# Merging paged sample attention with the even layer's output projection, all page loads begun by GpSimd

### What does this kernel compute?

```python
z = einsum('bqhd,bkhd->bhqk', q, k) / sqrt(64) + bias          # 8 heads of 64
mask = k_pos < q_pos
log_keep = where(mask, log_sigmoid(-z), 0)
suffix = cumsum(log_keep, axis=3, reverse=True) - log_keep
a = where(mask, exp(log_sigmoid(z) + suffix), 0)
o = einsum('bhqk,bkhd->bqhd', a, v)
...
k_all = concat([cache_k[page_table], k_new]); v_all = concat([cache_v[page_table], v_new])
mix = concat([pool_y, o]) * silu(gate)
y = h + mix @ w_out_even                                       # 1024 x 1024
```

### What does the change do?

Stages S and C become one stage, again called C, in which TensorE's program runs through 68 positions: 4 ahead of the first tile (beside the loads and splits of `w_out`), then 4 in each of the 16 prompt tiles. In each position of a tile TensorE does a quarter of the tile's projection (12 matmuls), and after it a piece of sample work. In positions -4 to 27 it turns one group of pages (one key page of each of 4 sequences) and scores the group before it; in positions 29 to 60 it multiplies one group of 4 value pages. The scan is cut into five pieces, one per position. The sample tile's projection comes after all others. With it:

- the scores go over q in the outer loop and over the four sequences in the inner one, so that successive matmuls go to different sets of 32 PSUM rows;
- one ring of 8 page buffers (`pg`) serves keys and values. All 256 pages are loaded by GpSimd, 4 in each position, two groups ahead of their use; each load waits until the page in its buffer has been read. GpSimd also does the norms' inverse roots, in the same in-order program;
- turned mix and turned norm share the two banks `p_t`: `turn_mix(t)` waits until ScalarE has copied tile t-3's turned norm;
- `o_all` is gone: stage B copies into a small `o_sb`, SyncE stores 16 halves of 256 KB in DRAM (`oT_even`), and stage C loads 256 KB back for each tile. SyncE's chunk loads in stage B are put behind these stores' waits, and the stage ends only when the last store has landed;
- `h1` takes the place of `x` as well: x of tile t+1 is loaded there after the store of tile t-1's h1;
- stage C's constants are loaded by ScalarE's queue, the loops are written out.

```diff
@@ stage_b, SyncE and VectorE
-            for pr in range(1, PAIRS):
+            for pr in range(PAIRS):
                 for c in range(CHUNKS):
-                    chunk(pr, c)
+                    half = pr * CHUNKS + c
+                    if half < 2:
+                        chunk(1, half)
+                    sp.wait_ge(s_o, half + 1)
+                    sp.dma_start(io["oT_even"][:, pr, c * CW_:(c + 1) * CW_], o_sb[:, half % 2, :]).then_inc(s_oo[half % 2], 16)
+                    if c == CHUNKS - 1 and pr + 1 < PAIRS:
+                        chunk(pr + 1, 2)
+                        chunk(pr + 1, 3)
...
+            for i in range(2):
+                sp.wait_ge(s_oo[i], 16 * (PAIRS * CHUNKS // 2))
...
-                    dve.tensor_copy(o_all[:, pr, (t + 1 - KB) * P:(t + 1) * P],
-                                    p_o[(pr * CHUNKS + t // KB) % 2][:, :]).then_inc(s_o, 1)
+                    half = pr * CHUNKS + t // KB
+                    if half >= 2:
+                        dve.wait_ge(s_oo[half % 2], 16 * (half // 2))
+                    dve.tensor_copy(o_sb[:, half % 2, :], p_o[half % 2][:, :]).then_inc(s_o, 1)
@@ stage_c, the page loads
+        def page_read(eng, n):
+            if n < KG * GB:
+                eng.wait_ge(s_tr, use_of["k", n // GB, n % GB] + 1)
+            else:
+                eng.wait_ge(s_av, n - KG * GB + 1 + (1 if n >= (KG + NPG) * GB else 0))
+
+        def load_page(eng, n):
...
+            if n >= RING:
+                page_read(eng, n - RING)
+            at = (g * GB + bb) * NPG + j
+            phys = eng.value_load(table[0:1, at:at + 1], min_val=0, max_val=n_phys - 1)
+            eng.dma_start(pg[:, n % RING, :], io[cache][0, bass.ds(phys, 1), :, :, :].rearrange("o p h d -> p (o h d)")).then_inc(
+                s_page[n % RING], 16)
@@ stage_c, SyncE
+            for pos in positions:
...
+                if pos >= 0 and pos % 4 == 0 and t + 2 <= NT:
+                    if t + 1 < NT:
+                        sp.wait_ge(s_mlo, 2 * t + 2)
+                    sp.wait_ge(s_mt, t + 1)
+                    load_mix(t + 2)
+                if pos >= 0 and pos % 4 == 3:
+                    store_h1(t)
+                    if t >= 1:
+                        store_xT(t - 1)
+                        if t + 1 <= NT:
+                            next_x(t - 1)
@@ stage_c, TensorE
+            def score(grp):
...
+                for q in range(4):
+                    for bb in range(GB):
+                        mm = pe.matmul(p_z[NS * bb:NS * bb + NS, j % 4 * P:(j % 4 + 1) * P], qz[:, g, bb, q, :],
+                                       kpT[:, grp % 2, bb, q, :], start=(q == 0), stop=(q == 3), skip_group_check=True)
...
+            for t in range(NT):
+                if t < NT - 1:
+                    turn_mix(t + 1)
+                for i in range(4):
+                    project(t, i // 2, range(KC // 2 * (i % 2), KC // 2 * (i % 2 + 1)))
+                    sample_work(4 * t + i)
+                if t > 0:
+                    turn_xn(t - 1)
...
+            turn_mix(NT)
+            for n in range(2):
+                project(NT, n, range(KC))
@@ stage_c, GpSimd
+            for pos in positions:
+                t = pos // 4
+                if group_after(pos) is not None:
+                    load_group(pool, group_after(pos))
+                if pos >= 0 and pos % 4 == 3:
+                    norm(t)
...
+            norm(NT)
```

More of the change, by code:

```diff
@@ L912, in stage_s @@
[L912 to L948, removed]
@@ new lines, in stage_c, with k_group, v_group, scored @@
+        positions = range(-PRE, 4 * NT)
+        def k_group(pos):
+            return pos + PRE if pos + PRE < KG else None
+        def v_group(pos):
+            n = pos + PRE - KG - 1
+            return n if 0 <= n < KG else None
+        def scored(pos):
+            n = pos + PRE - 1
+            return n if 0 <= n < KG else None
+        def chain(pos):
+            for g in range(GROUPS):
+                c = pos + PRE - (g + 1) * NPG - 1
+                if 0 <= c < NCH:
+                    return g, c
+            return None
@@ new lines, in stage_c, with uses_at @@
+        uses = []
+        for pos in positions:
+            if k_group(pos) is not None:
+                uses += [("k", k_group(pos), bb) for bb in range(GB)]
+            if chain(pos - 1) is not None:
+                uses.append(("a",) + chain(pos - 1))
+        use_of = {name: n for n, name in enumerate(uses)}
+        def uses_at(pos):
+            out = []
+            if k_group(pos) is not None:
+                out += [("k", k_group(pos), bb) for bb in range(GB)]
+            if chain(pos - 1) is not None:
+                out.append(("a",) + chain(pos - 1))
+            return out
@@ L1197, in _, with turn_mix @@
         def _(pe):
-            def split(out, l_hi, l_lo, r_hi, r_lo, first, last):
-                pe.matmul(out, l_hi, r_hi, start=first, stop=False)
-                pe.matmul(out, l_hi, r_lo, start=False, stop=False)
-                return pe.matmul(out, l_lo, r_hi, start=False, stop=last)
-            def post(t):
+            def turn_mix(t):
+                pe.wait_ge(s_mix_in[t % 2], 16 * (t // 2 + 1))
+                if t > 0:
+                    pe.wait_ge(s_mlo, 2 * t)
+                if t == NT:
+                    pe.wait_ge(s_xr, 2 * (NT - 1))
+                elif t >= 3:
+                    pe.wait_ge(s_xr, 2 * (t - 2))
+                for k in range(KC):
+                    mm = pe.transpose(p_t[k // 4][:, k % 4 * P:(k % 4 + 1) * P], mix[:, t % 2, k * P:(k + 1) * P], ident[:, :])
+                mm.then_inc(s_mt, 1)
@@ new lines, in sample_work @@
+            def sample_work(pos):
+                names = uses_at(pos)
+                for name in names[0:2]:
+                    turn_bank(name)
+                if scored(pos) is not None:
+                    score(scored(pos))
+                if v_group(pos) is not None:
+                    sum_values(v_group(pos))
+                for name in names[2:]:
+                    turn_bank(name)
+            pe.wait_ge(s_in, 16 * len(loads))
+            pe.matmul(p_o[:, 0:1], row_head[0:H0, :], bias_h[:, :], start=True, stop=True).then_inc(s_bias, 1)
@@ new lines, in _ @@
+            turn_mix(0)
+            for pos in range(-PRE, 0):
+                sample_work(pos)
+            for t in range(NT):
[4 more added lines that the diff above has]
+                    sample_work(4 * t + i)
+                if t > 0:
+                    turn_xn(t - 1)
+            pe.wait_ge(s_own, GROUPS)
+            for pr in range(H0 // 2):
+                for g in range(GROUPS):
+                    mm = pe.matmul(p_z[:, pr * NS:(pr + 1) * NS], own[:, g, pr * P:(pr + 1) * P],
+                                   to_token[:, g * NS:(g + 1) * NS], start=(g == 0), stop=(g == GROUPS - 1))
@@ L1242, in _ @@
+            mm.then_inc(s_tok, 1)
+            turn_mix(NT)
+            for n in range(2):
+                project(NT, n, range(KC))
+            turn_xn(NT - 1)
+            turn_xn(NT)
         @block.scalar
         def _(act):
-            def post(t):
+            load_all(act, s_in, loads)
+            act.wait_ge(s_bias, 1)
+            act.activation(bias[:, 0:1], p_o[:, 0:1], ACT.Copy).then_inc(s_b2, 1)
+            act.activation(bias[:, 1:2], p_o[:, 0:1], ACT.Copy, scale=-1.0).then_inc(s_b2, 1)
@@ L1259, in body, with norm @@
[L1259 to L1269 removed]
+            def norm(t):
@@ new lines, in _ @@
+            for t in range(NT):
+                if t < NT - 1:
+                    m_lo(t + 1)
+                for i in range(4):
+                    sample_work(4 * t + i)
+                    if i == 1:
+                        residual(t, 0)
+                residual(t, 1)
+            dve.wait_ge(s_tok, 1)
+            dve.tensor_copy(o_new[:, :, 0:NS], p_z[:, 0:H0 // 2 * NS].rearrange("p (q n) -> p q n", n=NS)).then_inc(s_out, 1)
+            dve.wait_ge(s_out, 1)
+            m_lo(NT)
```

648 lines of the change are left out of this document (336 added, 312 removed).

### What does the profiler show before the change?

One profiled execution on the slowest core, in us unless ns is written; L12 is line 12 of the kernel. 1 busy time (PEld: TensorE's weight loads), 2 busy tenths in 40 slices (PEclk: granted clock), 3 DMA queues, 4 the chain that ended last, 5 costly groups with the idle time before them and its releaser, 6 DMA issues. The chain is left out here.

```text
span 3578.1 us, 56273 instructions
## 1 busy us (share of the span) xinstructions
PE 3209.0 (90%) x20296; PEld 2750.2 (77%) x20296; DVE 1566.3 (44%) x2396; ACT 1249.2 (35%) x2919; POOL 898.1 (25%) x1226
## 2 busy tenths in 40 slices
PE   7999699959999896968979999999966999995799
PEld 5888488848878672727869999999946999994487
DVE  2111233448888721213226555553115677664322
ACT  3212222239999720213323111111124556551100
POOL 0000023326666512110000000000016667653000
PEclk9999799979999998988989999999977999996799
DMA  4111333362231156564443222222114444433343
GB/s 133 56 50 37 116 100 114 107 163 62 46 72 37 31 166 219 163 213 159 161 156 108 66 64 69 72 72 87 64 59 107 123 122 122 118 93 78 119 141 122
DMA packets 374315, 372.73 MB, mean 104 GB/s; under 512 B 81799, under 2 KB 292112, under 8 KB 370003
## 3 DMA queue, kind: packets, MB, share of 16 engines
q1 hardware_dynamic: 362591, 335.01, 31.7%
q0 software_dynamic: 10240, 33.56, 2.9%
q10 hardware_dynamic: 1296, 1.71, 0.2%
HBM read 257.65 MB, written 112.74 MB: 104 GB/s over the span
## 5 line engine op out<-in xcount | busy, mean ns | idle before, releaser
L1578 PE MATMUL D_ps_y<-D_xT_hi,D_w_hi 128*128 128x416 f32 x1280 | 453.0, 354 | 9.4 <-DVE D_xT_lo L1714 9.4
L1579 PE MATMUL D_ps_y<-D_xT_lo,D_w_hi 128*128 128x416 f32 x1280 | 449.1, 351 | 0.0
L1580 PE MATMUL D_ps_y<-D_xT_hi,D_w_lo 128*128 128x416 f32 x1280 | 448.8, 351 | 0.0
L816 DVE TENSOR_TENSOR_SCAN B_left<-B_ps_z,B_left,B_one 128x512 f32<-128x512 f32 (+3 forms) x272 | 289.7, 1110 | 19.4 <-ACT B_ps_z L777 17.2
L859 POOL TENSOR_TENSOR B_a<-B_take,B_left 128x512 f32<-128x512 f32 (+3 forms) x272 | 256.1, 959 | 140.8 <-PE B_ps_a L729 81.6
L1578 PEld LDWEIGHTS D_ps_y<-D_xT_hi,D_w_hi 128*128 128x128 f32 x1280 | 240.6, 188 | 12.0 <-issue 9.5
L1580 PEld LDWEIGHTS D_ps_y<-D_xT_hi,D_w_lo 128*128 128x128 f32 x1280 | 240.7, 188 | 3.1
L1579 PEld LDWEIGHTS D_ps_y<-D_xT_lo,D_w_hi 128*128 128x128 f32 x1280 | 241.3, 189 | 2.0
L775 ACT ACTIVATE B_take<-B_ps_z,B_bias 128x512 f32<-128x512 f32 (+3 forms) x320 | 209.2, 654 | 25.1 <-PE B_ps_z L719 18.2
L714 PE MATMUL B_ps_z<-B_qk 128*128 128x128 f32 (+3 forms) x928 | 192.0, 339 | 26.9 <-DVE B_bias L802 26.1
L777 ACT ACTIVATE B_ps_z<-B_ps_z,B_bias 128x512 f32<-128x512 f32 (+3 forms) x320 | 201.6, 630 | 0.0
(11 more groups left out here) (392 smaller groups left out, 6838.7 us busy)
## 6 DMA issues: line engine op xcount, KB each, us to landing
scratch_strips<-D_out SPq DMA_DIRECT2D x32, 1040.0 KB, 4.7
scratch_turned<-Q_turned SPq DMA_DIRECT2D x17, 1024.0 KB, 5.9
S_kp<-in_cache_k SPq DMA_DIRECT2D x64, 256.0 KB, 2.8
S_kp<-in_cache_k POOLq DMA_DIRECT2D x64, 256.0 KB, 2.9
S_vp<-in_cache_v SPq DMA_DIRECT2D x64, 256.0 KB, 4.5
S_vp<-in_cache_v POOLq DMA_DIRECT2D x64, 256.0 KB, 4.5
D_w_raw<-in_w_in_odd SPq DMA_DIRECT2D x32, 512.0 KB, 5.9
B_qk<-scratch_turned SPq DMA_DIRECT2D x30, 384.0 KB, 10.5
```

Source lines behind the costliest of these rows:

```text
L816: dve.tensor_tensor_scan(buf[:, hh, at:at + w][:, ::-1], p_z[n % Z][:, 0:w][:, ::-1], one[:, 0:1].to_broadcast([P, w]), buf[:, hh, at + w: ...
L1578: pe.matmul(dst, w_hi[:, slot, k, :], xT_hi[:, k, cols], start=(k == 0), stop=False)
L1579: pe.matmul(dst, w_hi[:, slot, k, :], xT_lo[:, k, cols], start=False, stop=False)
L1580: mm = pe.matmul(dst, w_lo[:, slot, k, :], xT_hi[:, k, cols], start=False, stop=(k == KC - 1))
```

### How long did it take before?

| | us |
|---|---|
| median of 3 runs | 3580.77 |
| lowest, highest | 3580.74, 3580.97 |
| the profiled execution, its time | 3579.74 |
| the profiled execution, its span from first to last instruction | 3578.1 |
| TensorE busy, VectorE busy, ScalarE busy, GpSimd busy | 3209.0, 1566.3, 1249.2, 898.1 |

### Did it help?

New time over old: 0.9575, so faster.

The changed kernel takes 3428.95 us (median of 4 runs, 3425.46 to 3434.49) against 3580.87 for the kernel before: ratio 0.9575, 95% interval 0.9558 to 0.9592. Forecast were 3420 us and a range of 3380 to 3490. The profiled execution took 3425.46 us, its span is 3423.8.

A forecast was written before the change was run, and what follows sets the result against it. TensorE was to bound key tiles, the page loop value tiles. Terms 2.5 + 41 + 192 + 180 + 14.4 + 33 = 463 us against 623.6, 161 less: 3579.7 - 161 = 3419, forecast 3420 us, range 3380 to 3490.

The forecast's parts named there:

- start and four positions: Merged stage until tile 0's projection begins: 41 us (bounds 33 and 50), about half of 21 us of page transfers hidden.
- tiles 0 to 6: Seven tiles with key pages, set by TensorE: 27.4 us each (26.4 and 35.8 with scores at the bounds), 192 us.
- positions 28 to 63: Eight tiles' worth with value pages at 22.5 us, 180 us, plus four positions without pages, 14.4 us.
- tail: Sample tile alone at the stage's end: 8 us of TensorE idle, 12 for its projection, 13 after it; 33 us.
- lower bound: Key positions: 32 scoring instructions for a group of four pages take at least 0.86 us, at most 3.2; 1.1 taken.
- page loop: Value tiles: issue 4.6, landing 4.5, multiplying 0.9 and waking, 10.4 us for two positions, 20.8 a tile.
- The stall for ScalarE: Each tile, before `turn_mix`: TensorE waits 1.5 us until ScalarE has made two copies from the shared banks.
- A: Key positions: scores gain nothing from the new order, 2.1 us more in each of 28, +59, 3479 us; chance 8%.
- B: Memory is the limit: pages land after 8 us, value tiles 28 us, key tiles 30, 3482 us; chance 15%.
- C: All limits overlap cleanly: value tiles 20.3 us, key tiles 26.4, start 36, 3390 us; chance 14%.
- D: GpSimd is held up writing page loads: a loss from 2.12 us a load, 3677 us at 2.5; chance 3%.
- E: The change is not what it says; the prediction found in the diff that it is; no chance given.

The follow-up runs named there:

- run 9: Changed kernel with the three slowest constant loads (new keys, new values) moved from ScalarE's to SyncE's queue: 3434.42 us, ratio 0.9583.
- run 10: The same move of three constant loads, on the version with 12 page buffers, odd pages by SyncE and mix turned later: 3386.10 us, 0.9446.
- run 6: Changed kernel with each page load bringing only half the columns (128 KB for 256 KB): 3417.61 us, ratio 0.9530.
- run 4: Changed kernel with pages 1 and 3 of each group loaded by SyncE instead of GpSimd: 3415.58 us, ratio 0.9531.
- run 11: Changed kernel with 12 page buffers and odd pages loaded by SyncE, mix turned as before: 3403.19 us, ratio 0.9492.
- run 1: Changed kernel with the scores' order undone (sequence in the outer loop, q in the inner): 3463.76 us, ratio 0.9667.
- run 7: Changed kernel without the 128 value page loads, stale key pages multiplied instead: 3406.67 us, ratio 0.9501.
- run 2: Changed kernel with a ring of 12 page buffers instead of 8: 3416.63 us, ratio 0.9534.
- run 12: Changed kernel with 12 page buffers and the mix turned later, all pages loaded by GpSimd: 3401.72 us, ratio 0.9494.
- Run 5: Changed kernel with the next tile's mix turned after a tile's first position instead of before it: 3421.58 us, ratio 0.9551.
- run 8: Changed kernel with 12 page buffers, odd pages loaded by SyncE and the mix turned later: 3387.10 us, ratio 0.9449.
- Run 3: Changed kernel with a small memset and a wait for it ahead of each GpSimd page load: 3560.83 us, ratio 0.9927.

### Why was the prediction right, and where it was not?

| term | predicted | measured |
|---|---|---|
| end of stage B | 2.5 | 2.2 |
| start and four positions | 41 | 44.4 |
| tiles 0 to 6 | 192 | 191.8 |
| positions 28 to 63 | 194.4 | 196.8 |
| tail | 33 | 32.5 |
| sum | 463 | 467.7 |

The boundaries after are the first DMA at 1239.12, `turn_mix(1)` at 1283.48, that of tile 7 at 1475.3, the samples' own work at 1672.1, and 1704.61. The end of B: from the last copy to the next stage's first DMA 3.76 us, 1.53 before. The profiled time was forecast at 3419 and came to 3425.5: 4.7 us are this table's, 1.5 lie in a stage B that ended later. In the tail the pieces were 6.4 us without a matmul of the projection, 12.8 for it and 13.3 behind it, for 8, 12 and 13: a right sum, from errors that cancel.

**Start: the only term off by over 3 us.** I let half of the page transfers hide beside the splitting of w_out. But nothing could start: in S the first matmul came 8.0 us after the first DMA, here 16.0.
```profile
1255.16 0.58 PE L1215 MATMUL C_ps_o<-C_bias_h,C_row_head 8*128 8x1 f32 x2 [19.85 <-DMA C_to_token<-in_consts]
```
Runs 9 and 10 rule out the order in ScalarE's queue, and run 6 points at the DMA engines, 0.97 busy meanwhile: with half of the page bytes the first matmul came after 12.8 us and tile 0 after 39.2. The term that I had mis-sized is the share of the page transfers that hides. Whether it helps to begin the constants ahead of the pages was not tried.

**Key tiles: right sum from errors that cancel.** Scores took 0.81 us, below even my lower bound of 0.86 and not 1.1, which is 0.29 less in each of four positions; the position took 5.72 for 6.04 and the plain tile 26.1 for 27.4. Against that I left out two terms: six tiles took 163.0 where six times 26.0 make 156. Turning the first group's weights and scoring the new keys make the third and fourth of the six intervals between h1 stores 30.7 and 26.9 us. The last, 28.2, is something else. GpSimd makes the inverse root of a norm behind page loads in its in-order program; ScalarE waits for it, is late with the split of the mix, VectorE is late behind ScalarE, and TensorE waits for VectorE's copy of a turned page (timelines of GpSimd, ScalarE and PE):
```profile
1450.60 0.56 POOL L1448 TENSOR_TENSOR C_rstd<-C_ms,C_half 128x1 f32<-128x1 f32 x1
```
```profile
1451.25 1.15 ACT L1267 ACTIVATE C_xn<-C_h,C_rstd 128x1024 f32<-128x1024 f32 x1 [3.23 <-POOL C_rstd L1448]
```
```profile
1454.94 1.09 PE L1149 MATMUL C_ps_k<-C_ident,C_pg 128*128 128x128 f32 x8 [2.06 <-DVE C_kpT L1363]
```
In runs 4 and 11, where GpSimd has half of the loads, this interval takes 26.0 us. Apart from it, run 1 shows that TensorE is the limit. The Trainium skill (TensorE: Matmul & The Clock Gate, Part 3 on packing) has 2.38 times for three column sets, with 512 columns; here, with 128 columns, four sets did 32 instructions in the time that one set took for 8, 3.9 times, and the measurement decides. Against the old order inside this kernel (run 1, 2.19 us) it is 2.7 times.

**Value tiles: right size, wrong reason.** 22.7 us a tile on the mean for 22.5, which is luck as far as the loop goes. The floor of 19.4 was right (19.1, run 7), GpSimd's 19.4 was right too. What failed is the page loop, 10.4 us for two positions: halving the transfers (run 6) gave 1.0 us a tile and not 3.4. By the prediction's own sign (the page loop ends last in the value part) this half of the mechanism was wrong. The excess of 3.5 us over the floor goes when the ring is longer and GpSimd has half the loads (run 11), and only a part with either. My explanation of it, which fits these runs but was not isolated: TensorE takes pages unevenly, three positions of 4.0 us and then 7.2 across a tile's border with both turnings and the stall, while GpSimd delivers a group each 4.62 us (4 x 1.155) at best and stands at a full ring during part of the border. 7.2 + 3 x 4.62 + 0.9 for the norm is 22.0. PE's timeline of the kernel after, value instructions of four successive positions:
```profile
1517.94 1.06 PE L1194 MATMUL C_ps_o<-C_pg,C_aT 128*32 128x512 f32 x8
...
1525.10 1.07 PE L1194 MATMUL C_ps_o<-C_pg,C_aT 128*32 128x512 f32 x8
...
1529.10 1.05 PE L1194 MATMUL C_ps_o<-C_pg,C_aT 128*32 128x512 f32 x2
1530.91 1.04 PE L1194 MATMUL C_ps_o<-C_pg,C_aT 128*32 128x512 f32 x2 [0.76 <-DMA C_pg<-in_cache_v]
1532.72 1.81 PE L1194 MATMUL C_ps_o<-C_pg,C_aT 128*32 128x512 f32 x4 [0.77 <-DMA C_pg<-in_cache_v]
...
1537.45 1.06 PE L1194 MATMUL C_ps_o<-C_pg,C_aT 128*32 128x512 f32 x8
```
The border takes 7.16 us, the next position 4.00 and the one after it 8.35: there TensorE waits for one page after the other. So the wait does not spread over three positions of 4.62 us, as my sum has it, but comes in one piece. A ring of two groups did not even that out. A longer one should, but only as far as the supplier is faster than the mean demand, and GpSimd alone, with 19.4 us, is not. Even that does not account for all: runs 2 and 12 took 21.4 and 21.2 us a tile, 2 us more than GpSimd needs, of which 0.8 in run 2 is the wait for VectorE. Which of issue, order behind the norm and landing makes the rest stays open.

**The stall for ScalarE** was there, 1.5 us before each `turn_mix`. Run 5 gained 0.24% by removing it (its interval touches the changed kernel's, but its six key tiles are 6.1 us shorter), run 8 against run 11 0.43%, since there it was also the limit in the value tiles.

**Rivals.** A: run 1 is near it, and cost 0.9%, not 1.7%. B: refuted for the tiles by runs 6 and 8; in the stage's start the DMA engines do seem to be the limit. C: a mean value tile of 20.3 or less appears only when GpSimd has half of the loads and the ring is longer (runs 8, 10, 11) or when there are no value loads (run 7). D: loads stayed at 536 ns with VectorE's copies beside them, so the rule of the Trainium skill (SBUF — State Buffer, "two separate sides") on VectorE blocking DMAs changed nothing, as read; no cast within SBUF of that kind ran beside the page loads, so no run here puts the rule itself to a test. Run 3 bears out that slower loads eat up the gain, and somewhat sooner than D's price had it. E: did not arise.

### What carries over to other kernels?

Merging two stages with opposite limits can be priced from the old trace, tile by tile, and this one came within 5 us of 468, in part because errors cancelled; but list every instruction that moves in, also those that run only once, and ask what the start looks like when both stages' loads come together. Where one engine must feed another through a ring, compare more than mean rates: a supplier needing 19.4 us a tile and a consumer needing 19.1, with a ring of two groups between them, took 22.7. And work that others wait for, such as the norm's inverse root, comes late when it stands behind page loads in the same in-order program. Before calling memory the limit at 0.87 and 289 GB/s, remove half of the bytes.

### What did the hardware show that I had not expected?

Four sets of 32 PSUM rows in turn take 0.81 us for 32 scoring instructions, as much as 8 take in one set. A 0.15 us memset and a wait for it, ahead of a load on GpSimd, lengthened the load's period by 0.75 us, from 1.155 to 1.9. Three slow loads took 6.4 us of ScalarE's queue (3.39 for the new keys, 3.04 for the new values), and 3.2 us of SyncE's (1.56 and 1.61). The queue is not the only difference: on ScalarE's queue they took 4.6 us with half pages (run 6) and 8.1 with half of the page loads on SyncE (run 4). And moving them changed nothing at the end: under a DMA share of 0.97 the first matmul, which waits for the last constant, came 0.3 us earlier with that constant issued 6 us earlier.
